# RWKV pairs: decay and rate products as two row tiles at once, the former pair's mean at the second level

### What is the reference?

```python
w = -jax.nn.softplus(-(w0 + jnp.tanh(xw @ w1) @ w2).astype(f32)) - 0.5
decay = jnp.exp(-jnp.exp(w))
a = jax.nn.sigmoid((a0 + (xa @ a1) @ a2).astype(f32))
g = jax.nn.sigmoid(xg @ g1) @ g2
kk = kk / jnp.maximum(jnp.sqrt(jnp.sum(kk * kk, axis=-1, keepdims=True)), 1e-12)
o, S = _rwkv7_scan(r, decay, k, v, kk, a, S0.astype(f32))
mu = jnp.mean(o, axis=-1, keepdims=True)
var = jnp.mean(jnp.square(o - mu), axis=-1, keepdims=True)
o = (o - mu) * lax.rsqrt(var + RW_GN_EPS)
...
return (o * g) @ w_o, S, h[:, -1]
```

### Which lines change?

The products for decay and rate, each with 64 weight rows, were given one after the other, behind the second and the third level, into the same accumulator. Now both are given behind the third level, the decay on weight rows 0 to 63 into banks 0 and 1, the rate on rows 64 to 127 into banks 2 and 3. The former pair's mean moves from behind the fourth level to behind the second, and VectorE's centring with it, from behind its fourth level to before its third. The small products `sample_hw` and ScalarE's copies of them move from before the fourth level's second product, or its copies, to behind them. Waits are fitted to the new order.

```diff
--- before.py
+++ after.py
@@ -1156,8 +1156,24 @@
                     pe.wait_ge(S("rw_prep_ev"), upto(PREP_EV, "w", n))
                     over_tokens(a, rw_ls[n % 2][HD:P, :], rw_hwa[HD:P, :]).then_inc(S("rw_prep_mm"), 1)

+                def decay_and_rate(n):
+
+                    if n >= 2:
+                        pe.wait_ge(S("rw_oc"), n - 1)
+                    pe.wait_ge(S("rw_prep_ev"), upto(PREP_EV, "kn_rt", n))
+                    pe.wait_ge(S("rw_tm_ev"), upto(TM, "tms", n - 1))
+                    pe.wait_ge(S(f"rw_ls_in{n % 2}"), 32 * (n // 2 + 1))
+                    for hf in range(2):
+                        ts = slice(hf * HALF, (hf + 1) * HALF)
+                        w = pe.matmul(PS[:, hf, 0:HALF], rw_ls[n % 2][0:HD, :], rw_hwa[0:HD, ts], start=True, stop=True)
+                        if hf:
+                            w.then_inc(S("rw_prep_mm"), 1)
+                        a = pe.matmul(PS[:, 2 + hf, 0:HALF], rw_ls[n % 2][HD:P, :], rw_hwa[HD:P, ts], start=True, stop=True)
+                    a.then_inc(S("rw_prep_mm"), 1)
+
                 def bonus(n, a):
                     pe.wait_ge(S("rw_prep"), upto(PREP, "rk", n))
+                    pe.wait_ge(S("rw_prep_ev"), upto(PREP_EV, "a", n))
                     if n >= 2:
                         pe.wait_ge(S("rw_oc"), n - 1)
                     over_tokens(a, blocks, of_pair(rw_K, n)).then_inc(S("rw_prep_mm"), 1)
@@ -1277,11 +1293,13 @@
                     mm.then_inc(S("rw_dss_mm"), 1)


-                def mean(g):
+                def mean(g, a):
                     pe.wait_ge(S("rw_o_ev"), g + 1)
-                    if g < HEADS - 1:
-                        pe.wait_ge(S("rw_tm_ev"), upto(TM, "tms", g + 1))
-                    over_tokens(1, blocks, of_pair(rw_R, g)).then_inc(S("rw_gn_mm"), 1)
+                    if g < HEADS - 2:
+                        pe.wait_ge(S("rw_prep_ev"), upto(PREP_EV, "kn_rt", g + 2))
+                    elif g < HEADS - 1:
+                        pe.wait_ge(S("rw_masked"), upto(MASKED, "smp", g + 1))
+                    over_tokens(a, blocks, of_pair(rw_R, g)).then_inc(S("rw_gn_mm"), 1)

                 def variance(g, a):
                     pe.wait_ge(S("rw_gn_ev"), upto(GN_EV, "sq", g))
@@ -1290,6 +1308,8 @@
                 def gates(g):
                     if g + 2 < HEADS:
                         pe.wait_ge(S("rw_prep_ev"), upto(PREP_EV, "a", g + 2))
+                    elif g + 1 < HEADS:
+                        pe.wait_ge(S("rw_oc"), g + 1)
                     pe.wait_ge(S(f"rw_lg_in{g % 2}"), 16 * (g // 2 + 1))
                     over_tokens(0, rw_lg[g % 2], rw_hg).then_inc(S("rw_gn_mm"), 1)

@@ -1335,20 +1355,18 @@
                     turn(h, 2)
                     turn(h, 3)
                     level_2(2)
-                    if more:
-                        decay(n, 0)
+                    if former:
+                        mean(g, 0)
                     level(3).then_inc(S("rw_y_mm"), 1)
                     sample_inverse(h)
                     turn(h, 4)
                     level_2(3)
                     if more:
-                        rate(n, 0)
+                        decay_and_rate(n)
                     level(4).then_inc(S("rw_y_mm"), 1)
                     sample_inverse_2(h)
+                    level_2(4)
                     sample_hw(h)
-                    level_2(4)
-                    if former:
-                        mean(g)
                     level(5, (6, rw_zkt, rw_vtm, False)).then_inc(S("rw_y_mm"), 1)
                     if former:
                         gates(g)
@@ -1446,7 +1464,7 @@
                     matrix(0, k)
                 for h in range(HEADS):
                     pair(h)
-                mean(HEADS - 1)
+                mean(HEADS - 1, 1)
                 gates(HEADS - 1)
                 variance(HEADS - 1, 1)
                 for m in range(2):
@@ -1888,15 +1906,14 @@
                     turned(h, 2)
                     turned(h, 3)
                     level(h, 2)
-                    if more:
-                        decay(n, 0)
                     sample_y(h)
                     turned(h, 4)
                     level(h, 3)
                     if more:
-                        rate(n, 0)
+                        decay(n, 0)
+                        rate(n, 1)
+                    level(h, 4)
                     sample_hw(h)
-                    level(h, 4)
                     if more:
                         exps(n)
                     act.wait_ge(S("rw_y_mm"), INV * h + INV)
@@ -2634,10 +2651,10 @@
                     dve.tensor_tensor(rw_st0[s], rw_st0[s], PS[:, 5, :], ALU.add).then_inc(S("rw_state"), 1)


-                def centred(g):
+                def centred(g, a):
                     o = halves(of_pair(rw_R, g))
                     dve.wait_ge(S("rw_gn_mm"), upto(GN_MM, "mu", g))
-                    dve.scalar_tensor_tensor(o, acc(1), -1.0 / HD, o, ALU.mult, ALU.add).then_inc(S("rw_oc"), 1)
+                    dve.scalar_tensor_tensor(o, acc(a), -1.0 / HD, o, ALU.mult, ALU.add).then_inc(S("rw_oc"), 1)

                 def normed(g):
                     o = of_pair(rw_R, g)
@@ -2670,6 +2687,8 @@
                     sample_first_level(h)
                     if more:
                         key_norm(n, 0)
+                    if former:
+                        centred(g, 0)
                     level(h, 3)
                     if g >= 1:
                         gated(g - 1)
@@ -2679,8 +2698,6 @@
                     level(h, 4)
                     if more:
                         decays(n)
-                    if former:
-                        centred(g)
                     level(h, 5)
                     if more:
                         rates(n)
@@ -2796,7 +2813,7 @@
                     pair(h)
                 last = HEADS - 1
                 sample_state(last)
-                centred(last)
+                centred(last, 1)
                 out_rest(0)
                 for c in range(2):
                     low_part(rw_R, 3, c)
```

### Where does the old version spend its time?

The page is one execution under the profiler, slowest core; times in us unless marked ns, Lnnn a source line. Parts: engine busy times, 40 slices in busy tenths (PEclk is TensorE's granted clock), DMA queues, the critical chain, the costliest instruction groups (busy, mean ns, idle before and its releaser), DMA issues.

```text
span 3247.1 us, 79829 instructions
## 1 busy us (share of the span) xinstructions
PE 3109.1 (96%) x34084; PEld 2948.7 (91%) x34084; DVE 1777.2 (55%) x2950; ACT 1100.3 (34%) x1825; POOL 131.0 (4%) x247
## 2 busy tenths in 40 slices
PE   8999999999999999997998887999999999899998
PEld 7998899999887999997987776999999988899998
DVE  6776643445676543445457886543445767643343
ACT  3222322223555321222345664322223323322222
POOL 0000000001322000000000000000000000000000
PEclk9999999999999999999998998999999999999999
DMA  3222222233433222232220000322222222222222
GB/s 128 99 88 71 86 84 91 85 99 98 137 124 108 85 88 87 87 99 68 70 66 15 21 24 12 91 91 91 85 92 83 86 86 93 67 89 94 79 97 72
DMA packets 104589, 268.94 MB, mean 83 GB/s; under 512 B 12802, under 2 KB 45954, under 8 KB 104146
## 3 DMA queue, kind: packets, MB, share of 16 engines
q1 hardware_dynamic: 91346, 228.54, 21.8%
q0 software_dynamic: 13056, 37.64, 3.5%
HBM read 247.61 MB, written 18.52 MB: 82 GB/s over the span
## 4 chain that ended last, share of the span: by engine, by line
PE 86%; DVE 7%; ACT 3%; DVEq 2%; issue 1%; DMA 0%; SPq 0%; ACTq 0%
PE ps L640 72%; PE ps L1105 3%; PE ps L1083 1%; PE ps L721 1%; DVE arena_r L2048 1%; DVEq L2646 1%; PE ps L938 1%; PE ps L1115 1%; PE ps L779 1%; PE ps L962 1%; PE ps L802 1%; DVE arena L2496 1%; DVE arena L2583 0%; PE ps L787 0%; DVE rstd L2017 0%
## 5 line engine op out<-in xcount | busy, mean ns | idle before, releaser
L640 PE MATMUL ps<-arena_r 128*128 128x272 f32 x11136 | 1499.5, 293 | 59.1 <-DVE arena_r L2502 19.2
L640 PEld LDWEIGHTS ps<-arena_r 128*128 128x128 f32 x11136 | 1431.4, 191 | 103.1 <-issue 53.8
L640 PE MATMUL ps<-hb_r,arena_r 128*128 128x272 f32 x8448 | 1064.0, 288 | 0.3 <-DVE hb_r L2041 0.3
L640 PEld LDWEIGHTS ps<-hb_r,arena_r 128*128 128x128 f32 x8448 | 1061.8, 188 | 1.1 <-DVE hb_r L2041 0.8
L1517 ACT ACTIVATE arena_r<-ring 128x1024 fp32r<-128x1024 f32 (+1 forms) x240 | 275.4, 1147 | 916.5 <-PE ps L640 916.5
L2067 DVE TENSOR_TENSOR arena_r<-ring,arena_r 128x1024 fp32r<-128x1024 f32 (+1 forms) x240 | 319.8, 1333 | 143.1 <-ACT arena_r L1517 143.1
L2113 DVE TENSOR_TENSOR arena<-ps,rstd 128x544 f32<-128x544 f32 x88 | 63.8, 724 | 294.1 <-PE ps L640 294.1
L2134 DVE TENSOR_TENSOR x<-x,ps 128x544 f32<-128x544 f32 x64 | 46.2, 722 | 294.1 <-PE ps L640 294.1
L1499 ACT ACTIVATE arena_r<-ring 128x1024 fp32r<-128x1024 f32 x80 | 84.6, 1058 | 134.4 <-PE ps L640 129.5
L1564 ACT ACTIVATE arena_r<-arena 128x544 f32 (+1 forms) x88 | 58.0, 659 | 196.4 <-DVE arena L2118 196.4
L1105 PEld LDWEIGHTS ps<-arena 64*64 64x64 f32 x4096 | 95.0, 140 | 30.9 <-ACT arena L1829 10.9
(11 more groups left out here) (403 smaller groups left out, 2784.6 us busy)
## 6 DMA issues: line engine op xcount, KB each, us to landing
ring<-in_w_up SPq DMA_DIRECT2D x176, 512.0 KB, 3.5
ring<-in_w_mix SPq DMA_DIRECT2D x112, 512.0 KB, 3.5
ring<-in_w_down SPq DMA_DIRECT2D x64, 704.0 KB, 4.1
arena<-in_hg_s POOLq DMA_DIRECT2D x16, 512.0 KB, 3.8
out_hg_so<-arena POOLq DMA_DIRECT2D x16, 512.0 KB, 2.9
ring<-in_w_hgout SPq DMA_DIRECT2D x16, 512.0 KB, 3.5
arena<-in_cache_k SPq DMA_DIRECT2D x128, 64.0 KB, 1.9
arena<-in_cache_v POOLq DMA_DIRECT2D x128, 64.0 KB, 2.3
```

Of the source, the lines that this page charges most:

```text
L640: mm = pe.matmul(PS[:, 2 * a + hf, 0:HALF], part[:, ws], rhs[:, o:o + HALF], start=start and n == 0, stop=stop and n == 2)
```

### How fast was the old version?

| | before |
|---|---|
| median of 3 runs | 3246.5 us (3240.85 to 3248.48) |
| profiled execution, its own time | 3248.69 us |
| its span | 3247.1 us |
| granted TensorE clock, mean | 0.982 |
| PE busy | 3109.1 us (96%) |
| DVE busy | 1777.2 us (55%) |
| ACT busy | 1100.3 us (34%) |

### What was predicted before the run?

The prediction took the chain through ScalarE, not TensorE, to set the end after the fourth level. Pairs 1 to 6 add 6.5 us; sum plus 7 us, less about 2 us for stalls, leaves 5 to 6: 3252 us, range 3244 to 3258.

### What happened to the run time?

Run time stayed within half a per cent, up by 0.19%.

| | before | after |
|---|---|---|
| median of 13 runs | 3245.08 us (3240.85 to 3250.76) | 3254.08 us (3245.11 to 3256.7) |
| ratio to before, 95% interval | 1 | 1.0019 (1.0012 to 1.0027) |
| span of the profiled execution | 3247.1 us | 3252.5 us |
| PE / DVE / ACT busy | 3109.1 / 1777.2 / 1100.3 us | 3106.8 / 1775.7 / 1100.0 us |
| granted TensorE clock, mean | 0.982 | 0.981 |

What follows compares the result with a forecast made beforehand.

Steps and rivals of the forecast that it cites:

- The saved product: Mean removed from TensorE between the fourth level's second product and the fifth level: worth about 0 in pairs 1 to 6.
- The small copies: ScalarE's sample-token copies, now behind the wait for the fourth level's product, ahead of the exponentials: plus 0.89 us a pair.
- The centring: VectorE's centring between a reciprocal and the third level's mask, with 0.44 us free there: plus about 0.2 us a pair.
- Pair 0: First RWKV pair: pays 0.89 us, saves about 0.4 us with no 1.11 us product over the second level's 0.60 us copy.
- Pair 7: Last of the eight RWKV pairs: was to come out even.
- Stalls: TensorE instruction stalls following the late start, 1.22 us in the pair read: swallow about 2 us of the sum.
- If the two row tiles did not overlap: Slow case for the two 64-row products run side by side: each pair loses another microsecond, about 3258 us.

### Why was the prediction right in direction and size, in part by luck?

The forecast was 3252 us, in a range from 3244 to 3258 us, with a chance of 0.46 each for no measurable change and for slower by over 0.2%. Measured were 3254.08 us against 3245.08 us, with a ratio of 1.0019 (1.0012 to 1.0027), on the border between the two. The forecast added 5 to 6 us; the ratio gives about 6 us and the medians 9 us.

**The main cause is the place of ScalarE's small sample copies.** They used to run while ScalarE waited for the fourth level's second product. The change puts them behind it, ahead of the Exp table load, in a stretch that ScalarE works through almost without a gap while TensorE waits for its end. With that one reordering of ScalarE's queue alone in the kernel before, the ratio was 1.0017 (1.0008 to 1.0026). With the small products moved on TensorE as well it was 1.0019 (1.001 to 1.0028), as much as the whole loss; with both put back in the changed kernel it was 1.0000 (0.999 to 1.0009). In the traces the stretch from the level's copy to TensorE's next start grew from 5.68 to 6.45 us. The two other parts of the change about cancel: decay and rate as two row tiles gave 0.9991 (0.9982 to 1.0) by themselves, and the mean and its centring at their new places, added to that, led to 1.0000.

Point by point:

- *The saved product, the mean behind the fourth level, is worth nothing in pairs 1 to 6.* Right. TensorE has no filler behind the fourth level now, and its next start is still set by ScalarE: it comes later by the length of the small copies and no sooner for the missing product. TensorE's waits for the level masks rose from 2.4 us to 12.5 us over the eight pairs, time that it has and can't use. The row tiles save something at another place. With them alone (mean and small copies at their old places) the gain, 0.31 us in a pair, arises at the second level, where a product of 1.11 us stood over a copy of 0.60 us. The change fills that very place again with the mean.
- *The small copies cost 0.89 us in a pair.* Right in kind, too large. They cost 0.77 us: the 0.89 us reach from the start of the first to the end of the last, but the first one overlaps the copy ahead of it by 0.11 us (it starts at 1796.26 us, that copy ends at 1796.37 us). The Trainium skill, ScalarE: Activation LUTs, section What ACT_TABLE_LOAD costs, says that back-to-back ACTIVATEs overlap by about 93 ns. The trace agrees for this copy and for those of 512 or 544 columns, with 0.09 to 0.11 us; the four small copies among themselves show no overlap, each begins where the one ahead ends or 0.01 to 0.02 us later.
- *The centring costs 0.2 us in a pair.* Mis-sized. It cost 0.04 us over the kernel before: it overlapped the reciprocal ahead of it by 0.08 us and the mask overlapped it by another 0.09 us, so that the mask began 0.49 us after the reciprocal's end, and 0.45 us of that VectorE had free before. Against the kernel with the row tiles alone, where no product stands at this place, the mean and the centring together cost 0.37 us.
- *Pair 0 pays about 0.5 us: 0.89 us for the small copies less 0.4 us saved at its second level.* Wrong, it came out even: from TensorE's first product of pair 0 to the first level's mask of pair 1 it was 42.27 us before (1696.39 to 1738.66 us) and 42.20 us after (1694.99 to 1737.19 us). In pair 0 TensorE ran at the low clock behind the fourth level (granted clock 0.57 before, 0.58 after, in the 4.5 us from there), so it and not ScalarE set the time, and longer ScalarE work was hidden. The saving came (0.67 instead of 1.11 us from the end of the second level's second product to the third level), but about 0.3 us more went by behind the levels, 0.2 us of it in a stall (1.41 instead of 1.20 us).
- *Pair 7 comes out even.* Nearly: it was 0.42 us shorter, with a stall of 0.69 us behind the products instead of 1.55 us.
- *Stalls swallow about 2 us.* That is their size: over all pairs TensorE's waits on such stalls at the products by feature fell from 3.9 to 1.9 us, in pair 2 from 1.22 to 0.53 us. That the late start is the reason is not shown: with the row tiles alone, where nothing starts late, they were 2.5 us, with only ScalarE's queue changed 2.4 us.
- *If the two row tiles did not overlap, each pair would lose another microsecond.* They overlapped: both products together took 1.11 us, as long as one.
- *Nothing was said of TensorE's clock.* This step was missing. In the profiled executions TensorE was at 1.2 GHz for the first products of pairs 5 and 6 where it had been at 2.4 GHz, 1.5 us each (3.58 instead of 2.01 us for the same 36 instructions of pair 6), and in pair 2 a low clock at its beginning and at its first level cost 0.8 us. A wait for VectorE stands ahead of each of these beginnings, but not every such wait is followed by the low clock: 2.27 us ahead of pair 5 in the changed kernel was, 2.15 us ahead of pair 4 in the kernel before was not. Without these stretches the smaller terms, 6 x 0.81 = 4.9 us less 1.2 us for the stalls of pairs 2 and 4 and 0.5 us for pairs 0 and 7, would have given about 3 us in these two executions; the forecast of 5 to 6 us was met because two terms were too large and this one was left out. That is luck.

What stays open is how far the low clock belongs to the change. The traces can't settle it, as each kernel was profiled once: pairs 1, 2 and 7 begin at the low clock in the kernel before, pairs 1, 2, 5, 6 and 7 in the changed one, pairs 2 to 7 with only ScalarE's queue changed, and with the row tiles alone, the fastest kernel, pairs 1, 2, 4, 6 and 7 and most of pair 5. The times say more, as every run lists its mean granted clock. With only ScalarE's queue changed it was 0.983 on average, the same as in the kernel before, and the runs took 3250.9 us on average against 3245.7 us: the 5 us are there without a lower mean clock. For the whole change it was 0.9815 over 13 runs and 0.9829 over 48 of the kernel before. Among the runs at 0.981 or 0.982 the six of the changed kernel took 3253.5 us on average and the thirteen of the kernel before 3248.6 us. So about 5 us of the loss are there at the same mean clock, and an estimated 1 us goes with the lower one.

### What carries over to other kernels?

Small work that costs nothing while its engine waits costs nearly its full length once it is put behind that wait, if the chain runs through that engine there (0.77 us of 0.89 us here; nothing in pair 0, where TensorE was the longer one). Before moving a piece, read which engine's queue the chain runs through after the wait ends, and leave everything not needed there ahead of it. Taking a filler from TensorE paid only where the copy that it covers is shorter than the filler and TensorE was the one that the others waited for: 0.31 us behind the second level, nothing behind the fourth. A moved operation costs the time from its start to the next one's start less the gap that it fills, counted from its own start (0.57 us less 0.53 us for the centring), which is less than its recorded duration.

### What did the runs show of the hardware?

Two 64-row products with different weight rows and different banks ran at the same time: eight instructions took 1.11 us, as long as the four of one such product (1.11 us). The Trainium skill, TensorEngine Tiling (Array Packing), section Key Properties, says that different tiles can run LdWeights and Matmul in parallel. The trace agrees.

The low TensorE clock can hide almost entirely. In pair 5 of the changed kernel the fifth level's stretch ran with a gates product of 2.11 us and ended only 0.05 us later than without, because ScalarE's own work there is as long; with ScalarE's queue put back the same kind of stretch cost 0.84 us in pair 2. In this kernel a faster ScalarE exposes what TensorE's clock costs.
